# A two-layer block on one core: the scan's input products stacked into one 96-row fp32r pass, its output matrices kept in 32 columns

## What was changed

- The padded transfer shrinks from 128 x 512 to 128 x 320 values per tile. B now stands three times, in 32 rows each (rows 0 to 95), and C in 64 columns.
- ScalarE fetches the tile's 32 rows of `u` three times into `u_raw` by DMAs of its own queue (`at_fetch`), and rounds B and `u`, 96 rows each, to fp32r in `stack` (`at_stack`).
- GpSimd, in the new `low_halves(n)`, replaces rows 64 to 95 of B and rows 32 to 63 of `u` by the rest that the rounding left. So one pass over 96 rows adds hi·hi, hi·lo and lo·hi.
- TensorE does two fp32r products of 96 rows in place of two float32 products of 128 rows. Tiles 0 and 1 move from pieces 8 and 12 to 10 and 14; the others stay. TensorE waits for `stack_ready`.
- ScalarE makes two scaled copies of 64 columns in place of four of 128; GpSimd makes the 32 nonzero columns of each output matrix from these. The output matrices are cleared once, and there are four of them in place of two.

```diff
+at_fetch = lambda n: 10 if n < 2 else max(13, 4 * n + 4)
+at_stack = lambda n: (11, 13)[n] if n < 2 else 4 * n + 7
+at_input = lambda n: (10, 14)[n] if n < 2 else at_state(n)
...
-                for m in which(at_state, STATE_TILES, n):
-
-                    if m % 8 == 0:
-                        pe.wait_ge(biased_ready, m // 8 + 1)
-                    pe.wait_ge(bc_landed[m % STATE_RING], 16 * (m // STATE_RING + 1))
+                for m in which(at_input, STATE_TILES, n):
+                    pe.wait_ge(stack_ready, m + 1)
                     if m >= 2:
                         pe.wait_ge(v_read, m - 1)
-                    u = proj2[:, U2 + m // STATE_BLOCK, :]
-                    mm(ps_a[m % 2][:, 0:TOK], bc_pad[:, m % STATE_RING, 0, :], u, True, True)
-                    mm(ps_a[m % 2][:, TOK:], bc_pad[:, m % STATE_RING, 1, :], u, False, True).then_inc(v_ready, 1)
+                    u = stack[0:96, m % 2, 2 * P:]
+                    mm(ps_a[m % 2][:, 0:TOK], stack[0:96, m % 2, 0:P], u, True, True)
+                    mm(ps_a[m % 2][:, TOK:], stack[0:96, m % 2, P:2 * P], u, False, True).then_inc(v_ready, 1)
...
+                for m in which(at_fetch, STATE_TILES, n):
+                    act.wait_ge(biased_ready, m // 8 + 1)
+                    if m >= 2:
+                        act.wait_ge(stack_ready, m - 1)
+                    rows = slice(32 * (m % STATE_BLOCK), 32 * (m % STATE_BLOCK) + 32)
+                    for j in range(3):
+                        act.dma_start(u_raw[32 * j:32 * j + 32, m % 2, :], proj2[rows, U2 + m // STATE_BLOCK, :]
+                                      ).then_inc(u_landed[m % 2], 16)
+                for m in which(at_stack, STATE_TILES, n):
+                    act.wait_ge(bc_landed[m % STATE_RING], 16 * (m // STATE_RING + 1))
+                    if m >= 2:
+                        act.wait_ge(v_ready, m - 1)
+                    act.activation(stack[0:96, m % 2, 0:2 * P], bc_pad[0:96, m % STATE_RING, 0:2 * P], ACT.Copy)
+                    act.wait_ge(u_landed[m % 2], 48 * (m // 2 + 1))
+                    act.activation(stack[0:96, m % 2, 2 * P:], u_raw[0:96, m % 2, :], ACT.Copy).then_inc(stack_rounded, 1)
...
-                    act.activation(cz[:, m % 2, 0, :], c_re, ACT.Copy, scale=col(5))
-                    act.activation(cz[:, m % 2, 1, :], c_re, ACT.Copy, scale=col(8))
-                    act.activation(cz_t[:, m % 2, 0, :], c_im, ACT.Copy, scale=col(6))
-                    act.activation(cz_t[:, m % 2, 1, :], c_im, ACT.Copy, scale=col(5)).then_inc(out_scaled, 1)
+                    c = bc_pad[:, m % STATE_RING, 2 * P:]
+                    act.activation(c_part[:, m % 2, 0, :], c, ACT.Copy, scale=ssm[:, 5, m:m + 1])
+                    act.activation(c_part[:, m % 2, 1, :], c, ACT.Copy, scale=ssm[:, 8, m:m + 1]).then_inc(out_scaled, 1)
...
-                pool.tensor_tensor(z0, z0, cz_t[:, n % 2, 0, :], ALU.subtract)
-                pool.tensor_tensor(z1, z1, cz_t[:, n % 2, 1, :], ALU.subtract)
+                pool.tensor_tensor(z0, by_re[:, 0:32], by_im[:, 32:64], ALU.add)
+                pool.tensor_tensor(z1, by_im[:, 0:32], by_re[:, 32:64], ALU.subtract)
...
+            def low_halves(n):
+
+                pool.wait_ge(stack_rounded, n + 1)
+                b, u = stack[64:96, n % 2, 0:2 * P], stack[32:64, n % 2, 2 * P:]
+                pool.drain()
+                pool.tensor_tensor(b, bc_pad[64:96, n % STATE_RING, 0:2 * P], b.bitcast(F32), ALU.subtract)
+                pool.drain()
+                pool.tensor_tensor(u, u_raw[32:64, n % 2, :], u.bitcast(F32), ALU.subtract).then_inc(stack_ready, 1)
+                pool.drain()
...
             for n in range(STATE_TILES):
                 if n >= 2:
                     pool.wait_ge(x_ready, n - 1)
                 rotations(n)
+                low_halves(n)
                 if n:
                     imaginary(n - 1)
```

More of the change, by code:

```diff
@@ L218, in build @@
         p_hi, p_lo = over(2 * FT * T, ("p_hi", [P, 2, T], F32R), ("p_lo", [P, 2, T], F32R))
-        proj2, kpad, vpad, s2_buf, small2, bc_pad, cz, rot, turns, vrot, scn, xs, pr, cz_t = over(
+        proj2, kpad, vpad, s2_buf, small2, bc_pad, cz, rot, turns, vrot, scn, xs, pr, c_part = over(
             0, ("proj2", [P, PROJ2, T]), ("kpad", [P, KV_2, 2, T]), ("vpad", [P, KV_2, 2, 2, P]),
-            ("s2_buf", [P, 2, BLK]), ("small2", [P, 32]), ("bc_pad", [P, STATE_RING, 4, P]), ("cz", [P, 2, 2, P]),
+            ("s2_buf", [P, 2, BLK]), ("small2", [P, 32]), ("bc_pad", [P, STATE_RING, 2 * P + 64]), ("cz", [P, 4, 2, P]),
             ("rot", [P, 2, 3, T]), ("turns", [P, 2, 2, STATE_TILES, 16]), ("vrot", [P, 2, T]), ("scn", [P, 2, T]), ("xs", [P, 2, 2, T]),
-            ("pr", [P, 4, T]), ("cz_t", [P, 2, 2, P]))
+            ("pr", [P, 4, T]), ("c_part", [P, 2, 2, 64]))
         pT2_buf = tab[:, 0:BLK]
@@ L228, in build @@
         turn_t = tab[:, 2 * BLK + T:2 * BLK + 3 * T].rearrange("p (k t) -> p k t", k=2)
+        stack, u_raw = over(40 * T, ("stack", [P, 2, 4 * P], F32R), ("u_raw", [P, 2, T]))
         x2_hi, x2_lo, glu_v, glu_g = over(
@@ L272, in build @@
         scans_ready, x_im_ready = sem("scans_ready"), sem("x_im_ready")
+        u_landed = [sem(f"u_landed{i}") for i in range(2)]
+        stack_rounded, stack_ready = sem("stack_rounded"), sem("stack_ready")
         v_ready, v_read, x_ready, x_used = sem("v_ready"), sem("v_read"), sem("x_ready"), sem("x_used")
@@ L1575, in imaginary @@
             def imaginary(n):
-                z0, z1 = cz[:, n % 2, 0, :], cz[:, n % 2, 1, :]
+                k = n % STATE_BLOCK
+                z0, z1 = (cz[:, k, i, 32 * k:32 * k + 32] for i in range(2))
+                by_re, by_im = c_part[:, n % 2, 0, :], c_part[:, n % 2, 1, :]
+                if n >= STATE_BLOCK:
+                    pool.wait_ge(x_used, n - STATE_BLOCK + 1)
                 pool.wait_ge(out_scaled, n + 1)
-                pool.tensor_tensor(z0, z0, cz_t[:, n % 2, 0, :], ALU.subtract)
-                pool.tensor_tensor(z1, z1, cz_t[:, n % 2, 1, :], ALU.subtract)
+                pool.tensor_tensor(z0, by_re[:, 0:32], by_im[:, 32:64], ALU.add)
+                pool.tensor_tensor(z1, by_im[:, 0:32], by_re[:, 32:64], ALU.subtract)
                 pool.wait_ge(negated, n + 1)
@@ L1603, in _ @@
             add_squares(4)
+            def low_halves(n):
[6 more added lines that the diff above has]
+                pool.drain()
+            pool.memset(cz[:, :, :, :], 0.0)
             pool.wait_ge(turns_ready, 1)
@@ L1659, in padded @@
 def padded(v):
-    bc = np.zeros((P, STATE_TILES, 4, P), np.float32)
+    bc = np.zeros((P, STATE_TILES, 2 * P + 64), np.float32)
     for i, part in enumerate(("re", "im")):
@@ L1664, in padded @@
         for g in range(32):
-            ch, st = slice(16 * (g % 8), 16 * (g % 8) + 16), slice(64 * (g % 2), 64 * (g % 2) + 64)
-            bc[ch, g // 2, i, st] = vb[g].T
-            bc[st, g // 2, 2 + i, ch] = vc[g].T
+            ch, st = 16 * (g % 2), 64 * (g % 2)
+            for j in range(3):
+                bc[32 * j + ch:32 * j + ch + 16, g // 2, i * P + st:i * P + st + 64] = vb[g].T
+            bc[st:st + 64, g // 2, 2 * P + 32 * i + ch:2 * P + 32 * i + ch + 16] = vc[g].T
     return bc
```

10 lines of the change are left out of this document (3 added, 7 removed).

## The program it belongs to

```python
bu_re = jnp.einsum('gph,blgh->blgp', bb_re, ug)
bu_im = jnp.einsum('gph,blgh->blgp', bb_im, ug)
...
_, _, xs_re, xs_im = lax.associative_scan(combine, (a_re_t, a_im_t, bu_re, bu_im), axis=1)
y = (jnp.einsum('ghp,blgp->blgh', c_re, xs_re)
     - jnp.einsum('ghp,blgp->blgh', c_im, xs_im)
     + d_skip.reshape(SSM_GROUPS, SSM_GROUP) * ug)
```

## Baseline

| | |
|---|---|
| median of 3 runs | 2671.86 us (2671.49 to 2672.24) |
| profiled execution, span | 2672.7 us |
| TensorE busy | 2642.9 us, 99% |
| VectorE busy | 1804.4 us, 68% |
| ScalarE busy | 1274.7 us, 48% |
| GpSimd busy | 249.9 us, 9% |

### One profiled run, no edit

The page is one execution under the profiler, slowest core; times in us unless marked ns, Lnnn a source line. Parts: engine busy times, 40 slices in busy tenths (PEclk is TensorE's granted clock), DMA queues, the critical chain, the costliest instruction groups (busy, mean ns, idle before and its releaser), DMA issues.

```text
span 2672.7 us, 57540 instructions
## 1 busy us (share of the span) xinstructions
PE 2642.9 (99%) x22834; PEld 2628.9 (98%) x22834; DVE 1804.4 (68%) x2269; ACT 1274.7 (48%) x1548; POOL 249.9 (9%) x206
## 2 busy tenths in 40 slices
PE   9999999999999999999999999999999999999998
PEld 9999999999999999999999999999999999999998
DVE  5455555747888888864467999867576777775444
ACT  5334455345344444444455556554455555554442
POOL 1000000030000000001101665400100000000000
PEclk9999999999999999999999999999999999999999
DMA  7665556574555655556656555556656666666664
GB/s 256 193 199 175 150 161 182 169 213 148 173 195 196 196 194 189 196 191 203 192 168 200 174 163 157 155 183 200 194 183 195 196 194 193 191 190 197 195 191 141
DMA packets 137806, 496.71 MB, mean 186 GB/s; under 512 B 15425, under 2 KB 15425, under 8 KB 137537
## 3 DMA queue, kind: packets, MB, share of 16 engines
q1 hardware_dynamic: 137520, 494.20, 59.7%
q10 hardware_dynamic: 144, 0.52, 0.1%
HBM read 492.57 MB, written 2.10 MB: 185 GB/s over the span
## 4 chain that ended last, share of the span: by engine, by line
PE 89%; DVE 6%; DVEq 2%; ACT 1%; DMA 1%; issue 1%; ACTq 0%; SPq 0%
PE bank L432 86%; DVE w_lo L982 2%; PE ps_a L432 1%; PE ps_o L432 1%; PE ps_n L432 1%; DVE act_lo L1021 1%; PE ps_t L432 0%; DMA hT<-in_xT 0%; ACT w_hi L676 0%; DMA w_raw<-in_w_in 0%; ACT act_hi L742 0%; DVE hT L1046 0%; DVE pr L1309 0%; DVE rstd L1005 0%; DVEq L1299 0%
## 5 line engine op out<-in xcount | busy, mean ns | idle before, releaser
L982 DVE TENSOR_TENSOR w_lo<-w_raw,w_hi 128x1024 fp32r<-128x1024 f32 x928 | 1134.1, 1234 | 720.8 <-ACT w_hi L676 719.2
L676 ACT ACTIVATE w_hi<-w_raw 128x1024 fp32r<-128x1024 f32 x928 | 977.0, 1056 | 1185.9 <-PE bank L432 1045.3
L432 PE MATMUL bank<-act_hi,w_hi 128*128 128x256 f32 x5408 | 1275.3, 279 | 3.0 <-DVE gate_y L1350 2.5
L432 PE MATMUL bank<-act_lo,w_hi 128*128 128x256 f32 x5408 | 1264.9, 277 | 0.0
L432 PEld LDWEIGHTS bank<-act_hi,w_hi 128*128 128x128 f32 x5408 | 1014.9, 188 | 4.1 <-issue 2.7
L432 PEld LDWEIGHTS bank<-act_lo,w_hi 128*128 128x128 f32 x5408 | 1015.7, 188 | 0.7
L432 PE MATMUL bank<-act_hi,w_lo 128*128 128x256 f32 x5408 | 726.9, 277 | 2.7 <-DVE w_lo L982 2.7
L432 PEld LDWEIGHTS bank<-act_hi,w_lo 128*128 128x128 f32 x5408 | 666.6, 188 | 3.1 <-DVE w_lo L982 3.1
L432 PE MATMUL bank<-f_lo,w_hi 128*128 128x256 f32 x1408 | 327.9, 276 | 0.0
L432 PE MATMUL bank<-f_hi,w_hi 128*128 128x256 f32 x1408 | 327.9, 276 | 0.0
L432 PEld LDWEIGHTS bank<-f_lo,w_hi 128*128 128x128 f32 x1408 | 264.3, 188 | 0.0
(11 more groups left out here) (227 smaller groups left out, 1790.3 us busy)
## 6 DMA issues: line engine op xcount, KB each, us to landing
w_raw<-in_w_up SPq DMA_DIRECT2D x352, 512.0 KB, 4.2
w_raw<-in_w_in SPq DMA_DIRECT2D x252, 512.0 KB, 4.2
w_raw<-in_w_down SPq DMA_DIRECT2D x176, 512.0 KB, 4.2
w_raw<-in_w_out SPq DMA_DIRECT2D x64, 512.0 KB, 4.4
w_raw<-in_w_ple_gate SPq DMA_DIRECT2D x32, 512.0 KB, 4.5
w_raw<-in_w_branch_attn SPq DMA_DIRECT2D x16, 512.0 KB, 3.9
w_raw<-in_w_branch_a SPq DMA_DIRECT2D x8, 512.0 KB, 4.1
w_raw<-in_w_branch_b SPq DMA_DIRECT2D x8, 512.0 KB, 3.5
```

The source lines that it names most:

```text
L432: return pe.matmul(o, l, r, start=start, stop=stop, skip_group_check=True)
L676: act.activation(w_hi[:, k, 0:n, :], w_raw[:, k, 0:n, :], ACT.Copy).then_inc(hi_ready, 1)
L982: dve.tensor_tensor(w_lo[:, k, 0:n, :], w_raw[:, k, 0:n, :], w_hi[:, k, 0:n, :].bitcast(F32), ALU.subtract).then_inc(lo_ready, 1)
```

## Timing with the edit

The edit hardly moved the run time (+0.28%).

The changed kernel takes 2679.4 us in the median of 7 runs (2675.89 to 2680.53), the kernel before 2671.49 us in 7 runs beside them: ratio 1.0028, 95% interval 1.0017 to 1.0039. A second set of runs, on the chip of the last experiments, gave 2678.09 against 2672.16 us, ratio 1.0022 (1.0012 to 1.0032). So the change makes the kernel slower by 0.2 to 0.3%, 6 to 8 us, where 1.5 us were forecast. The profiled execution of the changed kernel took 2675.89 us, its span is 2674.1 us.

The account below looks back on a forecast made before the run. VectorE was taken to set the time until 1571 us, then TensorE with VectorE close behind. From the profiled 2672.7 us, − 2.4 + 0.8 + 3.1 gave 2674.2, as a median 2673.4 us; range 2666 to 2681.

Parts of the forecast that it names:

- the likeliest case: Whole kernel: time within 0.2% (5.3 us) of the kernel before, counted as no change; chance 0.66.
- What bounds the stage: Scan's part of the stage: VectorE sets the time until 1571 us, then TensorE with VectorE just fast enough.
- TensorE's saving per tile: Input products: two fp32r products at 0.23 us replace two float32 at 0.86 us, saving 0.63 us per tile, 10.1 in 16.
- Of it usable: TensorE behind 1571 us: 1.74 us of slack before head 12's `tab` plus 0.63 us at tile 15, gain 2.4 us.
- ScalarE even within 0.1 us: ScalarE, each tile: four 128-column copies out, two of 256 and two of 64 in, even within 0.1 us; charged 0.
- GpSimd against VectorE: Every tile: 1.7 us more GpSimd work lengthens VectorE's two-SBUF-operand operations by 0.19 us, 3.1 us in 16 tiles.
- The start: Tile 0's first stack and GpSimd's pushed-back rotations: 0.8 us added, between 0 and 2.9.
- GpSimd holds VectorE: Slower rival: each tile, VectorE waits for half a subtraction, 0.63 us, 10 us in all, giving 2683 us; chance 0.15.
- The first stack is late: Rival at the start: landing at 5.9 us delays VectorE's first turn by 2.9 us, giving 2676 us; chance 0.07.
- TensorE sets the time everywhere: Faster rival: the whole 10.1 us saved on TensorE come off, giving 2662 us; chance 0.13.
- The conversion: From profiled span to run time: the median lies 0.8 us below the span, so 2674.2 us becomes 2673.4.

Follow-up runs that it names:

- with eight tiles: Changed kernel with tiles 0 to 7 not stacked (float32 input products on 32 rows), tiles 8 to 15 stacked as before; ratio to the kernel before 0.9997.

## Review

### Why the prediction missed the loss

The range (2666 to 2681) holds the result and the forecast is 6 us below it; the likeliest case, within 0.2%, did not come. That the range holds the result is in part luck: its upper end was drawn towards the rival in which every tile loses 0.63 us to GpSimd, and most of the loss was made in the first tiles. Step by step:

- **What bounds the stage: right.** VectorE sets the pace and TensorE's relief turns into waits. The 9.7 us that TensorE is busy for less are more than the 6 that were named; its waits grew by as much (13.3 us against 3.7), and 3.9 us of them are for late stacks, which the prediction put at about 1.
- **TensorE's saving per tile, 0.63 us: right** (0.62). **Of it usable, 2.4 us: nearly right.** Taking it back cost 1.66 us, which is an upper bound.
- **ScalarE even within 0.1 us: right** for a tile of the changed kernel. By their starts the four copies of tile 0 took 1.17 us before (1487.23 to 1488.40); the two copies into `stack` take 0.63 and the two short ones 0.47, 1.10 in all. What the sum has no term for is the output part by itself, which gains 0.88 us when the input products stay as they were. TensorE waits there 0.5 us for `tab` in place of 1.0, and 2.8 in all against 3.7. That the shorter copies on ScalarE bring it fits but was not tried apart from GpSimd's narrower work.
- **GpSimd against VectorE, 0.19 us per tile: right in size** from tile 4 on: (7.72 − 5.85)/11 = 0.17, and 0.18 with eight tiles. GpSimd's added work is 20.4/16 = 1.3 us per tile, not 1.7. But the loss falls on another operation than the one named, so the size is partly luck. Over 1482 to 1721 us the mean of `w_lo` rises from 1370 to 1391 ns, against 30 to 50 ns named, and that of the scan from 689 to 734. Both rises are made in the first tiles. From 1545 to 1715 us, about from tile 4's turn to tile 15's, `w_lo` is as before and `vrot` pays (before, then the changed kernel):

```profile
L982 DVE TENSOR_TENSOR w_lo<-w_raw,w_hi 128x1024 fp32r<-128x1024 f32 x46 | 63.7, 1384 | 3.9 <-ACT w_hi L676 3.9
L1297 DVE TENSOR_TENSOR vrot<-pr 128x512 f32<-128x512 f32 x12 | 8.4, 702 | 1.1
```
```profile
L997 DVE TENSOR_TENSOR w_lo<-w_raw,w_hi 128x1024 fp32r<-128x1024 f32 x46 | 63.7, 1385 | 3.8 <-ACT w_hi L681 3.8
L1312 DVE TENSOR_TENSOR vrot<-pr 128x512 f32<-128x512 f32 x11 | 9.1, 828 | 1.0
```

  Eleven times 0.126 us are 1.4 of the 1.87 us lost from tile 4 to tile 15; the scan's mean is 679 ns there in both kernels. Without the low halves the means over the whole stretch are 682 for the scan and 703 for `vrot`. The prediction took scans for safe ground ("often reads of PSUM or scans"). The scan's inputs, `ssm` and `vrot`, both lie in SBUF. The Trainium skill, page "SBUF — State Buffer", section "SBUF: two separate sides", speaks of any VectorE operation with two SBUF inputs, against a GpSimd operation that reads SBUF, which takes in the scan; the runs here agree, with 1.05 and 1.16 us for the two scans of tile 0, which took 0.69 and 0.66 before.
- **The start, 0.8 us: the step that failed.** It measured 2.1 us at the first turn and 5.85 by tile 4, of which, at 0.17 per tile, 0.7 belong to the term above: some 5 us. Taking out the first two stacks gave 4.57 us back at the mark. Three parts of the step were wrong. First, the landing: 3.0 us were taken, the chain shows 4.8 for the fetch that counted (all 48: 1.8 to 5.1, median 2.7). Secondly, the issues: 0.41 us were taken from the earlier trace rows, the new ones take 0.61, and the rounding of piece 11 stood 2.99 us behind them. Thirdly, and this is the larger half, the pushed-back rotations and the subtractions behind them. The step saw the rotations come "beside VectorE's first turn and scan" and charged nothing for it, because it followed who waits for whom, and VectorE takes these results pieces later. But VectorE's operations become longer while GpSimd works, waited for or not. Against the stage's start the rotations of tile 1 began 10.4 us later (33.27 in place of 22.84 us), beside a `w_lo` and a scan that had been alone, and tile 1's subtractions came beside the next scan and `w_lo`. Between the two turns 2.43 us were lost; 0.93 with the rotations first, 0.13 without the subtractions. So it is the two together, GpSimd's work in one unbroken row beside VectorE, that cost the time.
- **The rivals.** "GpSimd holds VectorE" named the right mechanism and spread it evenly; with 0.17 us per tile it stays below its own bound of 0.28, and most of the loss came from the first tiles. "The first stack is late" named the right place and counted only the wait. Both at once were not on the list. "TensorE sets the time everywhere" is refuted by the pair issued four times.
- **The conversion.** The profiled execution before was taken to lie 0.8 us above the median. In every later run, of either kernel, the time is 1.7 to 1.9 us above the span, so that execution, with a span of 2672.7 us, was one of some 2674.5 us. Only the difference of 1.5 us went into the forecast, so this does not move it.
- **What stays open.** Start to mark explains 5.2 to 5.4 us, a ratio of 1.0020. The medians differ by 7.9 us in the first set and 5.9 in the second; both intervals hold 1.0020. If more than that is real, it lies ahead of the stage, where the start scatters over 5 us in all kernels; no row ties it to the change. Also open is why the two scans and `w_lo` pay in the first tiles and `vrot` in the later ones: which operation meets which was read from the traces, not varied.

### What to carry to other kernels

When an edit moves work of an engine whose operations lengthen those of the pacing engine, ask not only who waits for its results but what will now run beside it. Here rotations that came 8.6 us late lost 0.13 us between two turns by themselves, and 2.43 us together with the new subtractions. Where one engine's program paces a stage, relieve that engine; relief of another one is worth only its slack up to the next hand-over, here at most 1.7 of 9.9 us. And read a long stage by marks inside the trace: start, turns and end repeat here within 0.3 us, where the whole time scatters by 5.

### What the runs showed that was not expected

- A float32 pair of products on 32 rows costs TensorE 0.34 us more than the same pair padded with zeros to 128 rows, between the same neighbours (2.39 against 2.05 us).
- Three 32 KB copies inside SBUF occupy the issuing ScalarE for 1.8 us, 0.61 each, and what stands behind them waits: the rounding of piece 11 for 2.99 us, the stack of tile 1 for 0.99.
- GpSimd's operations lengthen VectorE's scans: the longest took 883 ns before and 1160 ns in the changed kernel, the shortest 664 and 659.
- In the changed kernel TensorE waits for 3.34 us until 1543.36 us. Behind the wait its granted clock is down: its products of 256 columns come every 0.213 us in place of 0.113 to 0.119, the lower level (1.2 of 2.4 GHz), until 1548.85 us. The table by stretch (columns as above) has mixtures of both levels in the two middle rows:

```profile
1535.00:1540.00 5.00, 4.33 (x35) 3.94 (x34) 4.82 (x6) 1.93 (x6) 3.34 (x5) 1.00 0.51 152
1540.00:1545.00 5.00, 1.66 (x6) 1.46 (x6) 4.67 (x7) 0.00 (x0) 4.41 (x4) 0.70 0.59 189
1545.00:1550.00 5.00, 5.00 (x28) 4.95 (x27) 4.38 (x6) 3.18 (x7) 4.56 (x5) 0.62 0.49 138
1550.00:1555.00 5.00, 5.00 (x44) 4.95 (x43) 4.58 (x11) 2.55 (x5) 2.02 (x4) 1.00 0.57 184
```

  This is not what makes the loss: without the low halves the same stretch, 1540 to 1571 us, shows the same 0.89 as the changed kernel, and from start to mark it takes as long as before (−0.04 us).
